# Attention scores of two head pairs interleaved over paired PSUM banks, and six output staging buffers for two, in a transformer layer

### What is the reference?

```python
def rms_norm(x, gain):
    xf = x.astype(jnp.float32)
    y = xf * lax.rsqrt(jnp.mean(xf * xf, axis=-1, keepdims=True) + EPS)
    return (y * gain.astype(jnp.float32)).astype(x.dtype)

def swiglu_ffn(x, w_gu, w_down):
    g, u = jnp.split(x @ w_gu, 2, axis=-1)
    return (jax.nn.silu(g) * u) @ w_down

# chunk_band_attention: each chunk of 64 queries attends to its own chunk and
# n_prev chunks before it: scores * 64**-0.5 + bias, softmax (branch B with a
# sink logit), times v. Branch A: 8 heads, 8 previous chunks. Branch B: 8 query
# heads on 2 key/value heads, 2 previous chunks.

    h = h + 0.5 * swiglu_ffn(rms_norm(h, ffn1_norm[i]), ffn1_w_gu[i], ffn1_w_down[i])
    u = rms_norm(h, mix_norm[i])
    qa, ka, va, qb, kb, vb = jnp.split(u @ w_in[i], split_points, axis=-1)
    ...
    ya = chunk_band_attention(qa, ka, va, A_PREV_CHUNKS, a_bias, None)
    ...
    yb = chunk_band_attention(qb, kb, vb, B_PREV_CHUNKS, b_alibi,
                              b_sinks[i].reshape(B_KV_HEADS, B_GROUP))
    ga, gb = jnp.split(jax.nn.sigmoid(u @ w_gate[i]), 2, axis=-1)
    merged = ga * (ya @ w_proj_a[i]) + gb * (yb @ w_proj_b[i])
    h = h + merged @ w_out[i]
    h = h + 0.5 * swiglu_ffn(rms_norm(h, ffn2_norm[i]), ffn2_w_gu[i], ffn2_w_down[i])
    ple_gate = jax.nn.sigmoid(rms_norm(h, ple_norm[i]) @ w_ple_gate[i])
    h = h + ple_gate * (p[i] @ w_ple_proj[i])
```

### Which lines change?

The list of staging buffers for the output grows from two (the buffers of the attention weights) to six; the other four lie in the query buffers QA and QB, which are idle from the end of `m3` on. In attention the chunks of heads 0 and 2 are paired with those of heads 1 and 3: the scores of a pair alternate between the two chunks, each with a bank of its own, and the two exponentials follow. Four banks instead of three serve the scores. The exponentials of a full branch A unit (six chunks) so come in the order 0, 3, 1, 4, 2, 5. The multiplications keep their order.

```diff
--- before.py
+++ after.py
@@ -161,6 +161,10 @@
     stg = [merged[:, 2 * i:2 * i + 2, :].bitcast(F32) for i in range(4)]
     stg = [s.rearrange("p a b -> p (a b)") for s in stg]
     ostg = [Pbuf[i][:, 0:2048].bitcast(F32) for i in range(2)]
+    for Q_ in (QA, QB):
+        for i in range(2):
+            ostg.append(Q_[:, 2 * i:2 * i + 2, :].bitcast(F32).rearrange("p a b -> p (a b)"))
+    NOST = len(ostg)
     ptmp = [Pbuf[i][:, 0:2560].bitcast(F32) for i in range(2)]
 
     def stg_res(i):
@@ -168,6 +172,13 @@
 
     def pbuf_res(i):
         return [R("p", i, c) for c in range(6)]
+
+    def ostg_res(i):
+        if i < 2:
+            return pbuf_res(i)
+        nm = "qa" if i < 4 else "qb"
+        c0 = 2 * (i % 2)
+        return [R(nm, c0 + a, qb_) for a in range(2) for qb_ in range(8)]
     sq = [sb("sq%d" % i, [128, 512], BF16) for i in range(4)]
     lnv = sb("lnv", [128, 512], F32)
     rstd = [sb("rstd%d" % i, [128, 512], F32) for i in range(2)]
@@ -594,32 +605,42 @@
                 for sl in ch:
                     chunk_of[sl] = ci
             u["chunk_of"] = chunk_of
-            for ci, ch in enumerate(chunks):
-                b = sbank_ctr[0] % 3
-                sbank_ctr[0] += 1
-                for j, sl in enumerate(ch):
-                    hh, kb = slots[sl]
-                    hd = 4 * g + hh
-                    kblk = m16 - (nkb_full - 1) + kb
-                    r0 = (hd % 2) * 64
-                    c = hd // 2
-                    if mixer == "A":
-                        lhsT = KA[r0:r0 + 64, c, kblk * 128:(kblk + 1) * 128]
-                        rhs = QA[r0:r0 + 64, c, qb * 128:(qb + 1) * 128]
-                        rd = [R("ka", c, kblk), R("qa", c, qb)]
-                    else:
-                        kvh = hd // 4
-                        lhsT = KB[r0:r0 + 64, kvh, kblk * 128:(kblk + 1) * 128]
-                        rhs = QB[r0:r0 + 64, c, qb * 128:(qb + 1) * 128]
-                        rd = [R("kb", kvh, kblk), R("qb", c, qb)]
-                    S.op("pe", lambda b=b, j=j, lhsT=lhsT, rhs=rhs: pe.matmul(
-                        ps[b][:, j * 128:(j + 1) * 128], lhsT=lhsT, rhs=rhs, start=True, stop=True),
-                        reads=rd, writes=[R("ps", b)], signal=(j == len(ch) - 1))
-                n = len(ch)
-                s0 = ch[0]
-                S.op("act", lambda b=b, n=n, s0=s0, P_=P_: act.activation(
-                    out=P_[:, s0 * 128:(s0 + n) * 128], in_=ps[b][:, 0:n * 128], func=AF.Exp),
-                    reads=[R("ps", b)], writes=[R("p", ui, ci)])
+            SB = [0, 1, 2, 7]
+            nch = len(chunks) // 2
+            for cp in range(nch):
+                pair = [(cp, chunks[cp]), (nch + cp, chunks[nch + cp])]
+                banks = []
+                for _ in pair:
+                    banks.append(SB[sbank_ctr[0] % 4])
+                    sbank_ctr[0] += 1
+                n = len(pair[0][1])
+                for j in range(n):
+                    for pi, (ci, ch) in enumerate(pair):
+                        b = banks[pi]
+                        sl = ch[j]
+                        hh, kb = slots[sl]
+                        hd = 4 * g + hh
+                        kblk = m16 - (nkb_full - 1) + kb
+                        r0 = (hd % 2) * 64
+                        c = hd // 2
+                        if mixer == "A":
+                            lhsT = KA[r0:r0 + 64, c, kblk * 128:(kblk + 1) * 128]
+                            rhs = QA[r0:r0 + 64, c, qb * 128:(qb + 1) * 128]
+                            rd = [R("ka", c, kblk), R("qa", c, qb)]
+                        else:
+                            kvh = hd // 4
+                            lhsT = KB[r0:r0 + 64, kvh, kblk * 128:(kblk + 1) * 128]
+                            rhs = QB[r0:r0 + 64, c, qb * 128:(qb + 1) * 128]
+                            rd = [R("kb", kvh, kblk), R("qb", c, qb)]
+                        S.op("pe", lambda b=b, j=j, lhsT=lhsT, rhs=rhs: pe.matmul(
+                            ps[b][:, j * 128:(j + 1) * 128], lhsT=lhsT, rhs=rhs, start=True, stop=True),
+                            reads=rd, writes=[R("ps", b)], signal=(j == n - 1))
+                for pi, (ci, ch) in enumerate(pair):
+                    b = banks[pi]
+                    s0 = ch[0]
+                    S.op("act", lambda b=b, n=n, s0=s0, P_=P_: act.activation(
+                        out=P_[:, s0 * 128:(s0 + n) * 128], in_=ps[b][:, 0:n * 128], func=AF.Exp),
+                        reads=[R("ps", b)], writes=[R("p", ui, ci)])
             E = EA if mixer == "A" else EB
             for pos, hh in enumerate(order):
                 hd = 4 * g + hh
@@ -827,7 +848,8 @@
 
     def store_out(tok0):
         for t in range(8):
-            st = ostg[t % 2]
+            oi = t % NOST
+            st = ostg[oi]
             for hf in range(2):
                 b = (2 * t + hf) % 8
                 for j in range(4):
@@ -838,10 +860,10 @@
                         reads=[R("h", k, t // 4), R("ident")], writes=[R("ps", b)],
                         signal=(j == 3))
                 evac_copy(st[:, hf * 512:(hf + 1) * 512], ps[b][:, :],
-                          [R("ps", b)], pbuf_res(t % 2))
+                          [R("ps", b)], ostg_res(oi))
             S.dma("sp", [lambda t=t, st=st: sp.dma_start(
                 out=out_d[tok0 + t * 128:tok0 + (t + 1) * 128, :], in_=st)],
-                "ostg%d" % (t % 2), reads=pbuf_res(t % 2))
+                "ostg%d" % oi, reads=ostg_res(oi))
 
     def dump_dbg(what):
         allr = list(S.res.values())
@@ -903,8 +925,8 @@
         if stop == "ple":
             dump_h(); break
         store_out(tok0)
-    S.wait_sem("sp", "ostg0")
-    S.wait_sem("sp", "ostg1")
+    for i in range(NOST):
+        S.wait_sem("sp", "ostg%d" % i)
     return nc
```

### What did one profiled run look like?

One profiled execution on the slowest core, in us unless ns is written; L12 is line 12 of the kernel. 1 busy time (PEld: TensorE's weight loads), 2 busy tenths in 40 slices (PEclk: granted clock), 3 DMA queues, 4 the chain that ended last, 5 costly groups with the idle time before them and its releaser, 6 DMA issues.

```text
span 3653.4 us, 55503 instructions; the slowest of 8 cores (3637.6 to 3653.4 us)
## 1 busy us (share of the span) xinstructions
PE 3293.9 (90%) x16976; PEld 1569.5 (43%) x16976; DVE 1926.1 (53%) x3664; ACT 1072.2 (29%) x1905; POOL 604.8 (17%) x648
## 2 busy tenths in 40 slices
PE   7997789998799789999879977999988997899997
PEld 3442444443444254444334424444434443544443
DVE  4663544664566354466446635446645663644664
ACT  3235432113211653211321154321132125532113
POOL 1110231113010023111301002311130100231112
PEclk9999689999899967999989996899998999689999
DMA  7763146665455213665445521355544542145552
GB/s 131 112 82 38 19 45 97 84 77 76 87 75 76 32 19 43 98 83 78 70 92 76 73 34 18 49 96 83 74 77 94 75 70 32 19 53 70 81 76 73
DMA packets 330971, 250.07 MB, mean 68 GB/s; under 512 B 28992, under 2 KB 297408, under 8 KB 330688
## 3 DMA queue, kind: packets, MB, share of 16 engines
q0 software_dynamic: 313408, 202.40, 43.5%
q1 hardware_dynamic: 17280, 44.14, 4.0%
HBM read 432.10 MB, written 16.78 MB: 123 GB/s over the span
## 4 chain that ended last, share of the span: by engine, by line
PE 77%; ACT 8%; DVE 6%; issue 5%; DMA 3%; DVEq 0%; ACTq 0%; POOL 0%; SPq 0%; POOLq 0%
PE ps L428 33%; PE ps L452 16%; PE ps L717 6%; PE ps L756 3%; PE ps L724 3%; PE ps L807 3%; PE ps L394 2%; DVE sb_ytok L668 2%; DMA out<-sb_P 2%; PE ps L615 2%; PE ps L481 2%; PE ps L554 2%; ACT sb_lnv L497 2%; ACT sb_rstd L500 2%; ACT sb_sq L492 1%
## 5 line engine op out<-in xcount | busy, mean ns | idle before, releaser
L428 PE MATMUL ps<-sb_xn,sb_ring 128*128 128x512 bf16 x5632 | 1325.6, 379 | 0.0
L457 DVE SCALAR_TENSOR_TENSOR sb_h<-ps,sb_h 128x512 f32<-128x512 f32 x1408 | 901.0, 683 | 348.9 <-PE ps L452 348.1
L428 PEld LDWEIGHTS ps<-sb_xn,sb_ring 128*128 128x128 bf16 x5632 | 551.3, 98 | 657.0 <-issue 0.7
L452 PE MATMUL ps<-sb_act,sb_ring 128*128 128x512 bf16 x2816 | 724.8, 379 | 0.2
L435 ACT ACTIVATE sb_sg<-ps 128x512 bf16<-128x512 f32 x352 | 210.5, 598 | 1415.2 <-PE ps L428 1400.4
L452 PEld LDWEIGHTS ps<-sb_act,sb_ring 128*128 128x128 bf16 x2816 | 272.1, 98 | 343.2 <-issue 24.2
L438 DVE TENSOR_TENSOR sb_act<-ps,sb_sg 128x512 bf16<-128x512 f32 x352 | 242.7, 691 | 321.5 <-PE ps L428 291.9
L327 POOL DMA_DIRECT2D sb_ring<-ffn_w_gu x176 | 156.9, 894 | 1008.7 <-PE ps L452 917.9
L620 ACT ACTIVATE sb_P<-ps 128x512 bf16<-128x512 f32 (+1 forms) x464 | 220.4, 543 | 104.3 <-PE ps L615 54.6
L481 PE MATMUL ps<-sb_xn,sb_ring 128*128 128x512 bf16 x896 | 232.4, 403 | 8.3 <-DVE sb_xn L404 8.3
L717 PE MATMUL ps<-sb_xn,sb_ring 128*128 128x512 bf16 x1024 | 237.7, 386 | 0.0
(11 more groups left out here) (94 smaller groups left out, 2546.1 us busy)
## 6 DMA issues: line engine op xcount, KB each, us to landing
sb_ring<-ffn_w_gu POOLq DMA_DIRECT2D x176, 512.0 KB, 9.4
sb_ring<-ffn_w_down POOLq DMA_DIRECT2D x88, 512.0 KB, 6.1
sb_merged<-x SPq DMA_DIRECT2D x32, 512.0 KB, 9.1
sb_ring<-w_in POOLq DMA_DIRECT2D x16, 1024.0 KB, 10.8
sb_ring<-w_gate POOLq DMA_DIRECT2D x32, 512.0 KB, 9.8
out<-sb_P SPq DMA_DIRECT2D x32, 512.0 KB, 4.5
sb_ring<-w_out POOLq DMA_DIRECT2D x8, 1024.0 KB, 10.3
sb_ring<-w_ple_gate POOLq DMA_DIRECT2D x8, 1024.0 KB, 10.5
```

The source lines that it names most:

```text
L428: S.op("pe", lambda W=W, b=b, k=k, jj=jj: pe.matmul(ps[b][:, :], lhsT=W[:, k, jj * 128:(jj + 1) * 128], rhs=xn[:, k, slab(s)], start=(k == ...
L452: S.op("pe", lambda jj=jj: pe.matmul(ps[b][:, :], lhsT=Wd[:, jj, m * 128:(m + 1) * 128], rhs=actb[ab][:, jj, :], start=(jj == 0), stop=(jj ...
L457: S.op("dve", lambda: dve.scalar_tensor_tensor(out=h[:, m, slab(s)], in0=ps[b][:, :], scalar=0.5, in1=h[:, m, slab(s)], op0=ALU.mult, op1= ...
```

### What were the times without the change?

| what | value |
|---|---|
| median time of three runs | 3647.14 us |
| profiled execution, its own time | 3654.44 us |
| its span (slowest core) | 3653.4 us |
| TensorE busy | 3293.9 us (90%) |
| VectorE busy | 1926.1 us (53%) |
| ScalarE busy | 1072.2 us (29%) |
| GpSimd busy | 604.8 us (17%) |
| mean granted TensorE clock of the slowest core | 0.912 of full speed |
| score matmuls, line 615, busy | 131.7 us for the 1120 of branch A |

### What did the forecast say?

Transfers were taken to bound the seams, ScalarE's exponentials and a nearly full VectorE attention. Gains of 18 us (three seams), 3 us (last stores) and 5 us (attention) summed to 26 us, giving 3621 us, range 3596 to 3650 us.

### What happened to the run time?

| what | before | after |
|---|---|---|
| median time | 3653.97 us | 3642.91 us |
| span of the profiled execution (slowest core) | 3653.4 us | 3642.3 us |
| mean span of the eight cores | 3644.7 us | 3637.6 us |
| mean granted TensorE clock of the slowest core | 0.912 | 0.907 |

What follows compares the result with a forecast made beforehand.

Steps and rivals of the forecast that it cites:

- The direction: Whole kernel: faster, by 26 us; chance 0.95 of staying within 2%, 0.03 of faster by over 2%.
- the mechanism at the seam: Between passes: six buffers remove the stores' waits, but transfers stay, DMA engines being busy with the next pass's weights too.
- the size of the slack: Seams between passes: 30 to 33 us of DMA work in 38 us, some 6 us to win per seam, 18 us over three.
- 5 us in attention: Attention, all passes: interleaving saves up to 77 us of TensorE time, little on the path behind ScalarE and nearly full VectorE.
- The stores of the last pass: End of the last pass: stores meet no weight loads, so six buffers gain about 3 us.
- The 77 us: Attention: upper limit of TensorE time saved, about 1.2 us of 2.5 us in each of 64 A units.
- The counter-case: Attention: 64 A units each lose an exponential and its multiplication, about 0.95 us, against 21 us won at stores; 3687 us.

### Why was the prediction wrong in its size?

**The main cause.** The kernel became only 10.6 us faster (ratio 0.9971) where 26 us were forecast, because both halves of the change remove a wait behind which another limit stood at once: at the seam between passes (output stored, next input loaded and transposed) the transfers themselves, in attention VectorE. The stores of the three seams took 22.0 us instead of 49.8 us on TensorE's timeline (mean of the cores), and the wait for the next input gave nearly all of it back, for the seams as a whole went from 122.1 to 119.5 us.

**The direction, and the mechanism at the seam, were right.** The prediction said that the waits for a staging buffer would go but the transfers stay, since the weights of the next pass are moved at the same time. With these weights fetched after the input instead, the changed kernel took 3604 to 3608 us and its seams 84.2 us. With two staging buffers and the weights fetched late, the seams took 95.9 us. Six buffers are thus worth 11.7 us over three seams where the transfers have room, and 2.6 us where they have none.

The Trainium skill, Trainium Kernel Development and Optimization, section Key Constraints, says that transfers issued from different engines' queues run on the same 16 DMA engines and interleave. The trace agrees: with the stores issued at once from SyncE's queue, the last weights of GpSimd's queue landed 34 to 36 us after the first store, instead of 20 us.

**The step that failed is the size of the slack.** The forecast added up 18 us at three seams, 3 us at the last stores and 5 us in attention; what came was 2.6, 3.9 and 1.1 us (mean of the cores). The 18 us were 6 us per seam, taken as idle time of the DMA engines by adding the tenths of the busy row (30 to 33 us of work in 38 us). Measured, a seam became 0.9 us shorter on the mean and 2.0 us on the slowest cores (130.3 to 124.2 us over three). Two later kernels with the same program at the seam put the mean at 1.6 and 1.9 us (116.4 and 117.2 us over three), so the exact size is uncertain, but it is far from 6.

Two things made the slack too large. The smaller one is the reading: a digit 9 is 90% or more and has no upper end, and the exact share of that stretch was 0.89, which is 34 us of 38 and leaves 4 us. The larger one is that packet time is not a fixed amount of work. From the first store to the landing of the last input tile (mean of the cores and seams) the same 8.0 MB took 31.3 us of packet time within 35.5 us before, and 34.8 us within 34.5 us after (packets overlap on an engine, so the time can exceed the stretch). So the 4 us of idle time did go, but with more transfers in flight the packets took 3.5 us longer, and the stretch became only 1.0 us shorter. Without the weights, with six buffers, 6.4 MB took 20.7 us of packet time within 22.8 us. What would have been worth adding up is the packet time by queue: over 90 us the weights took 26.6 us for 3.15 MB, the stores and loads 21.6 us for 6.29 MB.

**The stores of the last pass were sized well.** 3 us were forecast; 3.9 us came (19.1 to 15.2 us), with no weights beside them.

**Attention: the reason was right, the size again too large.** The prediction held that scores on the two halves of the partitions overlap when interleaved, saving up to 77 us of TensorE time, and that VectorE, nearly full, would let 5 us through. Sixteen branch A scores took 1.05 us where ten had taken 1.24. The other four of a unit wait for banks, so its twenty took 1.68 us in three pieces where they had taken some 2.5, and TensorE's busy time in the four stages fell by 36.4 us. (The 77 us could not have come: all scores of branch A together were busy for 131.7 us, half of which is 66, and 1120 of them make 56 full units, not 64.) The stages fell by 1.1 us. That VectorE held them is shown by relieving it: with the scaling of a unit in one instruction of 0.42 us instead of four in 1.46 us, attention fell from 400.0 to 345.1 us.

VectorE was not all of it. With that scaling, interleaving was worth 4.5 us of attention (345.1 against 349.6 us with the scores in the old order on three banks). With the fourth head's multiplication moved from GpSimd (1.39 us) to VectorE (0.49 us) as well, it was worth 9.7 us (334.3 against 344.0 us). The rest is still waited for at ScalarE: in one stage TensorE stood 12.1 us for banks that the exponentials had not emptied, against 6.1 us with the old order.

The Trainium skill, TensorEngine Tiling (Array Packing), section PSUM Bottleneck, says that packing the array makes TensorE faster but not the emptying of PSUM. The waits of 12.1 and 6.1 us agree.

**The counter-case did not come.** The fear was that VectorE's first two multiplications, waiting for three and five exponentials in the new order where two and three were enough, would slow attention by some 60 us. Each of the four stages stayed within 1.5 us of before (97.5 to 97.0 and 103.3 to 103.3 us for the first two).

**What stays open.** The change was not run with one of its halves alone; its parts are told apart by the stages, which do not overlap. Nor was the fourth score bank tried without the new order, so how much of the overlap it would have brought by itself is not known. At the seam, whether the engines or the memory behind them are what the transfers share was not separated, nor whether the weights are dear for their queue or for their small packets. The granted clock in attention lay near its lower level of 1.2 GHz (0.5) in all kernels: 0.54 to 0.56 before, 0.52 after, 0.53 to 0.55 and 0.56 to 0.60 with the one-instruction scaling, interleaved and in the old order, and 0.57 to 0.62 and 0.61 to 0.64 with the multiplication moved as well. The old order got a little more of 2.4 GHz both times, and how much of interleaving's small worth this took away was not separated.

### What carries over to other kernels?

Before a buffer is added to take away a wait for a transfer, look at the DMA engines in just that stretch: where they are as good as solid, the wait moves to the next transfer in the queue, and moving other traffic out of the stretch (here weights that are used only after the next pass's first weight group) is worth more. Do not count the gaps in a busy row as time to be won: here the packets grew longer when the gaps were filled. Before matmuls are packed, find the engine that ends last in that stage with its waits on itself counted: VectorE was busy for 77% of the stage, but its four scaling instructions of 0.28 us, each waiting for the one before, took 1.46 us. When a limit has been removed and the gain does not come, run the change with and without it again; the second limit shows only then.

### What was not expected of the hardware?

That scores on different halves of the partitions overlap was read from the time of a branch B unit: eight in 0.62 us, where ten of branch A took 1.24. The starts show that they overlap without being interleaved, and start out of the program's order. In the kernel before, a branch B unit issues four score matmuls on one half of the partitions, then four on the other. Their starts in the trace come in pairs:

```
1386.987 and 1387.001, 1387.068 and 1387.082, 1387.175 and 1387.188, 1387.282 and 1387.295 us
```

The two that signal (the fourth and the eighth of the program) are the last pair, 13 ns apart, so the second group ran beside the first, not behind it; it is the same in all 60 units of this core with eight scores. Accordingly branch B gained nothing: 0.62 us before, 0.61 us after. In branch A ten in a row lay on one half, and the other ten waited for a bank that an exponential held (0.25 us of idle TensorE).
